# Two modulation pieces between the sum of squares and the spreading product of three RMS norms

**Trace summary.** One profiled execution on the slowest core, in us unless ns is written; L12 is line 12 of the kernel. 1 busy time (PEld: TensorE's weight loads), 2 busy tenths in 40 slices (PEclk: granted clock), 3 DMA queues, 4 the chain that ended last, 5 costly groups with the idle time before them and its releaser, 6 DMA issues.

```text
span 3529.0 us, 41803 instructions
## 1 busy us (share of the span) xinstructions
PE 3388.7 (96%) x16652; PEld 2773.8 (79%) x16652; DVE 1622.6 (46%) x3349; ACT 565.6 (16%) x1191; POOL 45.5 (1%) x48
## 2 busy tenths in 40 slices
PE   8999999999999999999999888999999999998999
PEld 7787888888888888788885444688887888765888
DVE  5567223245683232255553644565556655444100
ACT  2121112111211022100003224100011000133100
POOL 0000000000000000000000010000000000010000
PEclk9999999999999999999999899999999999998999
DMA  5877547636876476333232120232322323222454
GB/s 178 223 198 240 174 147 211 164 117 172 228 219 197 151 207 182 100 90 102 72 91 60 54 48 13 72 101 78 87 81 72 108 72 93 59 90 37 131 161 114
DMA packets 655632, 440.70 MB, mean 125 GB/s; under 512 B 24336, under 2 KB 654512, under 8 KB 655312
## 3 DMA queue, kind: packets, MB, share of 16 engines
q1 hardware_dynamic: 652416, 430.28, 42.4%
q0 software_dynamic: 1552, 6.07, 1.0%
q10 hardware_dynamic: 1472, 1.68, 0.2%
HBM read 436.94 MB, written 1.05 MB: 124 GB/s over the span
## 4 chain that ended last, share of the span: by engine, by line
PE 92%; DVE 4%; ACT 2%; issue 1%; DMA 0%; POOL 0%; ACTq 0%; DVEq 0%
PE psum L1796 46%; PE psum L1988 23%; PE psum L2011 11%; PE psum L2207 2%; PE psum L1933 2%; PE psum L1803 2%; PE psum L2189 1%; DVE arena L1671 0%; PE psum L2152 0%; PE psum L2134 0%; PE psum L1872 0%; PE psum L1812 0%; PE psum L2092 0%; PE psum L2176 0%; PE psum L1858 0%
## 5 line engine op out<-in xcount | busy, mean ns | idle before, releaser
L1796 PE MATMUL psum<-hh,ring 128*128 128x256 f32 (+2 forms) x5344 | 1262.8, 395 | 7.9 <-ACT hh L1160 4.8
L1796 PEld LDWEIGHTS psum<-hh,ring 128*128 128x128 f32 (+1 forms) x5344 | 1010.5, 191 | 236.8 <-issue 102.4
L1796 PE MATMUL psum<-arena,ring 128*128 128x256 f32 x1568 | 343.2, 382 | 8.2 <-DVE arena L1530 5.5
L1796 PEld LDWEIGHTS psum<-arena,ring 128*128 128x128 f32 x1568 | 299.7, 191 | 51.4 <-DVE arena L1530 6.3
L1988 PE MATMUL psum<-hh,arena 128*128 128x256 f32 x1056 | 252.8, 383 | 8.1 <-issue 5.6
L1988 PE MATMUL psum<-hh,ring 128*128 128x256 f32 x1056 | 247.1, 388 | 4.1 <-ACT hh L1160 4.0
L1988 PE MATMUL psum<-arena 128*128 128x256 f32 x1056 | 239.0, 379 | 0.0
L1988 PEld LDWEIGHTS psum<-hh,ring 128*128 128x128 f32 x1056 | 205.2, 195 | 35.4 <-issue 4.7
L1445 DVE SCALAR_TENSOR_TENSOR arena<-arena,par 128x255 f32<-128x255 f32 (+14 forms) x480 | 225.1, 469 | 17.0
L2011 PE MATMUL psum<-arena 128*128 128x256 f32 x1056 | 231.8, 379 | 0.0
L1988 PEld LDWEIGHTS psum<-hh,arena 128*128 128x128 f32 x1056 | 202.3, 192 | 37.0 <-issue 9.2
(11 more groups left out here) (262 smaller groups left out, 2854.3 us busy)
## 6 DMA issues: line engine op xcount, KB each, us to landing
ring<-in_ffn_w SPq DMA_DIRECT2D x176, 512.0 KB, 5.1
ring<-in_w_mod SPq DMA_DIRECT2D x72, 1024.0 KB, 7.6
ring<-in_w_in SPq DMA_DIRECT2D x54, 1024.0 KB, 5.3
ring<-in_w_up SPq DMA_DIRECT2D x88, 512.0 KB, 5.5
ring<-in_w_in SPq DMA_DIRECT2D x84, 512.0 KB, 5.3
ring<-in_w_down SPq DMA_DIRECT2D x16, 1408.0 KB, 7.0
ring<-in_ffn_w SPq DMA_DIRECT2D x12, 1536.0 KB, 6.6
ring<-in_ffn_w SPq DMA_DIRECT2D x12, 1280.0 KB, 5.8
```

The costliest lines, as they stand in the source:

```text
L1796: ins = mm(o[0:rows_, 0:T], w[:, k, c0:c0 + rows_], src[:, k, 0:T], start=(k == 0), stop=(k == kt - 1))
```

**Old kernel.**

| what | value |
|---|---|
| median of 3 runs | 3531.02 us |
| profiled execution | 3530.87 us, span 3529.0 us |
| mean granted clock of TensorE | 0.977 |
| busy: TensorE (PE) | 3388.7 us (96%) |
| busy: VectorE (DVE) | 1622.6 us (46%) |
| busy: ScalarE (ACT) | 565.6 us (16%) |
| mean DMA rate over the span | 124 GB/s from HBM |
| chain that ended last | PE 92%, DVE 4%, ACT 2%, issue 1% |

**Reference program.**

```python
def hybrid_layer(x, ...):                    # first block, twice
    h = rms_norm(x, norm1_g)                 # norm 0 of the layer
    proj = h @ w_in                          # 1024 x N_IN
    ...                                      # attention, two convolution branches, gates
    x = x + merged @ w_o
    u = causal_dwconv(rms_norm(x, norm2_g) @ w_up, ffn_conv_w) + ffn_conv_b   # norm 1
    u_gate, u_val = jnp.split(u, 2, axis=-1)
    return x + (jax.nn.silu(u_gate) * u_val) @ w_down

def second_block(x, c, ctx, c_ctx, w_mod, b_mod, ...):
    for l in range(DEPTH):                   # the modulation of the second block
        mx = jnp.split((jax.nn.silu(c) @ w_mod[l] + b_mod[l])[:, None, :], 9, axis=-1)
        mz = jnp.split(jax.nn.silu(c_ctx) @ w_mod[l] + b_mod[l], 9, axis=-1)
        ...
```

**Modification.**

`norm` used to put one step on the list, in which TensorE sums the squares and then spreads the inverse root. The spreading product is now a step of its own, and two modulation pieces stand ahead of it, except at the very first norm of the first layer. The iterator of the pieces is the same, so those that stand at the norms are the next ones in order, and the later places that call `mod(1)` run out two or four calls earlier; 72 pieces are made as before. The weight chunks of the pieces move on SyncE's list with them. ScalarE's and VectorE's steps are as they were.

```diff
     def norm(n):
         p.step("norm", l, n)
         p.job("ss", l, n)
+        if l or n:
+            mod(2)
+        p.step("spread", l, n)
         p.job("spread", l, n)
...
                             ins = mm(o[32 * g:32 * g + 32, 0:P], ones[:, 0:32], sq1[:, k, g * P:(g + 1) * P],
                                      start=(k == 0), stop=(k == KT - 1))
                     done(ins)
+                elif kind == "spread":
                     spread(job[("spread", l, r[0])], norm_index(0, l, r[0]), S)
```

**Predicted.** TensorE was taken to bound the kernel except for a short hole in each first-block norm; filling three gives back 1.57 us each, so 3531.0 - 4.7 = 3526.3 us, range 3522.5 to 3531.

**After the run.** The edit hardly moved the run time (-0.27%).

The kernel with the change took 3523.58 us (median of 9 runs, 3519.82 to 3525.36); the kernel before, run beside it, 3531.85 us (9 runs, 3530.93 to 3539.25). The medians differ by 8.3 us. The ratio of the runs is 0.9973, with a 95% interval of 0.9963 to 0.9982: faster by 0.27%, which is 9.5 us (6.4 to 13.1). The time lies inside the forecast range, but the gain is about twice the forecast 4.7 us, and a gain of over 0.2% had been given a chance of 0.12. The profiled execution of the changed kernel took 3519.82 us, with a span of 3518.0 us and a mean granted clock of 0.978.

The account below looks back on a forecast made before the run.

Parts of the forecast that it names:

- the forecast range: Whole kernel: the time was to lie between 3522.5 and 3531 us, likeliest 3526.3 us.
- a gain of over 0.2%: Whole kernel: the case of being faster by over 0.2%, given a chance of 0.12.
- the idle time of the three holes: TensorE before the spreading product at three first-block norms: 3 x 1.57 = about 4.7 us, all there is to win.
- what a piece costs where it is taken out: Later stretches losing pieces: 1.07 us busy per piece, so they become 2.1 us shorter per pair.
- how far the pieces reach past the hole: At each changed norm: two pieces overfill the 1.57 us hole, so the spreading product starts about 0.5 us later.
- the waits at the ends of the packs of twelve pieces: Ends of the modulation packs: these waits, 4.2 us in all, only move.
- two pieces in a row would make the weights late: At three norms: late chunks cost about 4 us each, 12 us in all, giving 3538 us; slower by over 0.2%: 0.06.

**Why the direction was right and the size was not.**

The prediction had the place and the sign right. TensorE is busy nearly throughout, has a hole while ScalarE takes the root and VectorE the reciprocal, and two modulation pieces fit there. It forecast 4.7 us and called the idle time of the three holes all there was to win. Measured were 8.3 us between the medians (3531.85 to 3523.58 us), or 9.5 us by the ratio of the runs (0.9973, 0.9963 to 0.9982), and 11.3 us when both kernels were run again (3536.3 to 3524.99 us, ratio 0.9968, 0.9956 to 0.9979). That the time fell inside the forecast range owes something to the width of the range: two terms of the sum were wrong, both on the low side.

**The main cause** is that a modulation piece is dear where it stood and almost free where it was put. Two pieces between the sum of squares and the spreading product lengthen that stretch from 3.51 to 3.60 us, by 0.09 us, and the same two take 2.40 us out of the up projections: 2.31 us a norm, 6.9 us over three norms. Both traces of the changed kernel show this, whatever the clock does in them.

**The step that failed first: what a piece costs where it is taken out.** The prediction let a pair of pieces give back 2.1 us, 1.07 us each, from the busy time of 77.1 us over 72 pieces. In the up stretch, the up projections behind norm 1, four projections and a piece repeat every 15.01 us, four projections alone take 13.81 us: 1.20 us a piece. The projections use products of 128x128 weights and the pieces products of 32 columns, and the busy time shows neither way of the change between them. With the pieces of the up stretch put in pairs and nothing else changed, a pair and eight projections repeat every 29.68 us and not every 30.02 us, 0.34 us less for one change to and fro less. So time can be won in a stretch in which TensorE waits for nobody, against what was held ahead of the prediction, that only stretches in which it waits can be won from. The Trainium skill, TensorEngine Tiling, Key Properties, says that changing the tiling mode drains TensorE. The runs here agree that the change costs time, 0.34 us for both ways. This term is worth 2 x 0.13 to 2 x 0.20 us a norm.

**The step that failed second: how far the pieces reach past the hole.** The prediction took the hole to be as wide as the idle time in front of the spreading product, 1.57 us, and let two pieces of 1.07 us run some 0.5 us over (2.14 less 1.57 is 0.57). But TensorE takes the first piece 1.57 us after the sum's first product, and the spreading product could not start until 3.51 us after it: 1.94 us of room. The pieces, which have the same 32 columns as the sum's products, need 2.03 us, so only 0.09 us lie outside. The Trainium skill, Perfetto Trace Analysis, Tensor Engine Instruction, says that a matmul's end in the profile is an estimate and not observed. That agrees with the trace of the changed kernel, where products of the pieces start at 1220.51 us, 0.11 us after the start of the sum's last products and 0.17 us before their recorded end. Here such ends made the hole look 1.57 us wide where the pieces had 1.94 us. The two terms together, 0.26 us for the two pieces (2.40 for 2.14) and 0.48 us for the hole (0.09 for 0.57) at each norm, are the difference between 4.7 and 6.9 us.

**What was left out: the clock.** The prediction named no effect of the hole on what follows it. In five traces with the hole open, or half open with one piece in it, half the clock (1.2 GHz) was granted for 3.4 us behind 8 of 15 norms, in each trace behind one at least; in three traces with the hole filled, behind none of 9. By chance alone that split of the traces comes in 1 case of 56, so the effect is likely but not settled. A long execution of the kernel before, 3540.3 us, had such a stretch behind all three norms, at 1.4 to 1.7 us each. If it is the filling that keeps them away, it is worth up to 5 us more in an execution that would have had all three, and nothing in one that would have had none. That would fit the differences of the medians, 8.3 and 11.3 us, which lie above 6.9 us. Nearly all of the step from 8.3 to 11.3 us lies with the kernel before, whose median was 3531.85 us in one group of runs and 3536.3 us in another. Why the clock falls where it does stays open. The Trainium skill, TensorE: Matmul & The Clock Gate, What's actually happening, says that a block which watches how busy TensorE has been gates its clock, and that the same kernel can differ from run to run in how many products run slowly. Both kernels agree that executions differ: their times range over 11 us (before) and 6.5 us (changed) with the mean granted clock at 0.974 to 0.977 and 0.976 to 0.978. The first traces of the two kernels differ by 11.0 us in their spans, and not all of that is the change's: the changed kernel's first trace lacked half clock at the start of the down projection, and had 6.8 us of it near 820 us instead of 10.2 us; both came back when the changed kernel was run again.

**What held.** The prediction let the waits at the ends of the packs of twelve pieces only move; they stayed at 4.2 us in all. It feared that two pieces in a row would make the weights late, at 12 us. They came in time: behind none of the three norms is there a wait for a chunk with two pieces. That fear was nearer than it looked, though: with three pieces in a row the first up projection waited 1.66 us for its weights in the first layer, and the kernel took 3523.46 us against 3531.44 us for the kernel before beside it, 8.0 us and no more than with two. With the two pieces put ahead of the sum, so that the hole stays open, the trace shows only 2.0 us saved by the program (the kernel took 3531.56 us against 3536.3 us), so the place is what matters. With one piece a norm, which the hole swallows whole (3.51 us as before), it took 3530.37 us against 3536.3 us; 3 x 1.20 = 3.6 us of that are the pieces gone from the up projections.

**What to carry to other kernels.**

Price a piece of work that is moved by the period of the pattern with it and without it, where it is taken out, not by its busy time: here 1.20 us against 1.07, and twice that a norm. Measure a hole on TensorE from start to start (1.94 us here, where the profile shows 1.57 us idle), and fill it with products that have as many columns of weights as those ahead of it: here such pieces added 0.86 us each behind the first one, and no handover. Fill it no further than the weights behind it can arrive: the third piece's gain of 0.34 us a norm, 1.0 us in all, was lost to a wait of 1.66 us at one norm, which had been 0.74 us.

**What the runs showed of the hardware.**

- Going from products with 128 columns to products with 32 and back costs TensorE 0.34 us beyond the products themselves; between two sets with 32 columns no such cost was seen (a second piece in a row adds 0.86 us, and so does a third).
- A hole of 1.94 us on TensorE, or what a single piece left of it, was followed in 8 of 15 cases by 3.4 us at half clock, although TensorE was busy for nearly all of the stretches on either side. In 9 cases the hole was filled and only the wait behind the spreading product was left, 0.74 us in seven of them and 0.78 and 1.66 us in two, and no half clock followed. These are five traces and three, so the link is likely and not settled.
- The kernel before took 3529.45 to 3540.41 us over 28 runs; the runs near 3540 us have a mean granted clock of 0.974, those near 3530 us of 0.976 to 0.977.
